# VectorE's order within an attention head: next keys' low part and turned probabilities ahead of the mLSTM weight sums

**Trace summary.** One profiled execution on the slowest core, in us unless ns is written; L12 is line 12 of the kernel. 1 busy time (PEld: TensorE's weight loads), 2 busy tenths in 40 slices (PEclk: granted clock), 3 DMA queues, 4 the chain that ended last, 5 costly groups with the idle time before them and its releaser, 6 DMA issues.

```text
span 430.6 us, 5119 instructions; the slowest of 8 cores (418.9 to 430.6 us)
## 1 busy us (share of the span) xinstructions
PE 409.0 (95%) x2019; PEld 333.9 (78%) x2019; DVE 275.2 (64%) x311; ACT 221.2 (51%) x257; POOL 99.1 (23%) x68
## 2 busy tenths in 40 slices
PE   6899979999999999699997999999999899999996
PEld 5688858888888888488886789998555688888895
DVE  2361333634898225975059688636675999999991
ACT  3366551610122433120488687426635898887760
POOL 4051041020202202487229434444000000000000
PEclk9999989999999999899999999999999999999999
DMA  7999650031111117211047554484867999999941
GB/s 182 246 296 335 207 190 13 2 97 49 50 49 49 50 49 245 77 70 50 0 146 234 206 191 158 165 321 147 290 242 249 312 319 345 342 322 312 354 185 49
DMA packets 22144, 77.45 MB, mean 180 GB/s; under 512 B 2756, under 2 KB 3156, under 8 KB 22120
## 3 DMA queue, kind: packets, MB, share of 16 engines
q1 hardware_dynamic: 21816, 76.77, 54.0%
q0 software_dynamic: 304, 0.35, 0.5%
HBM read 76.52 MB, written 0.52 MB: 179 GB/s over the span
## 4 chain that ended last, share of the span: by engine, by line
PE 71%; DVE 13%; DMA 9%; SPq 3%; issue 2%; ACT 2%; DVEq 0%
PE PS L429 6%; PE PS L430 6%; PE PS L431 6%; DMA W_raw<-w_slots 6%; PE PS L820 5%; PE PS L822 4%; PE PS L821 4%; DMA xT<-x_by_dim 4%; PE PS L443 3%; PE PS L444 3%; PE PS L442 3%; PE PS L687 3%; PE PS L694 3%; PE PS L689 3%; PE PS L688 3%; DVE W_lo L410 2%
## 5 line engine op out<-in xcount | busy, mean ns | idle before, releaser
L893 ACT ACTIVATE W_hi<-W_raw 128x1024 fp32r<-128x1024 f32 x113 | 117.1, 1058 | 82.0 <-PE PS L431 21.8
L410 DVE TENSOR_TENSOR W_lo<-W_raw,W_hi 128x1024 fp32r<-128x1024 f32 x84 | 100.0, 1241 | 33.9 <-ACT W_hi L893 33.3
L410 POOL TENSOR_TENSOR W_lo<-W_raw,W_hi 128x1024 fp32r<-128x1024 f32 x29 | 72.9, 2521 | 124.4 <-ACT W_hi L893 124.4
L429 PE MATMUL PS<-W_hi,actT_hi 128*128 128x512 f32 x128 | 50.6, 396 | 3.9 <-DVE em_col L1341 3.9
L430 PE MATMUL PS<-W_lo,actT_hi 128*128 128x512 f32 x128 | 50.6, 395 | 0.0
L431 PE MATMUL PS<-W_hi,actT_lo 128*128 128x512 f32 x128 | 50.5, 394 | 0.0
L820 PE MATMUL PS<-W_hi,h_hi 128*128 128x512 f32 (+1 forms) x96 | 36.6, 381 | 1.4 <-DVE W_lo L410 1.4
L822 PE MATMUL PS<-W_hi,h_lo 128*128 128x512 f32 (+1 forms) x96 | 35.9, 374 | 0.0
L821 PE MATMUL PS<-W_lo,h_hi 128*128 128x512 f32 (+1 forms) x96 | 35.7, 372 | 0.0
L429 PEld LDWEIGHTS PS<-W_hi,actT_hi 128*128 128x128 f32 x128 | 24.4, 191 | 10.1 <-DVE q_aug L1337 4.3
L488 PE MATMUL PS<-W_hi,actT_hi 128*128 128x512 f32 x64 | 25.3, 396 | 4.0 <-DVE actT_lo L1160 4.0
(11 more groups left out here) (249 smaller groups left out, 777.6 us busy)
## 6 DMA issues: line engine op xcount, KB each, us to landing
W_raw<-w_slots SPq DMA_DIRECT2D x125, 512.0 KB, 6.6
X<-x SPq DMA_DIRECT2D x8, 512.0 KB, 13.7
xT<-x_by_dim SPq DMA_DIRECT2D x7, 512.0 KB, 10.3
W_raw<-w_slots SPq DMA_DIRECT2D x2, 256.0 KB, 4.8
g_ffn_bc<-g_ffn SPq DMA_DIRECT2D x1, 512.0 KB, 4.6
x_own<-x SPq DMA_DIRECT2D x1, 512.0 KB, 7.2
G_raw<-w_gates SPq DMA_DIRECT2D x1, 448.0 KB, 8.8
xT<-x_by_dim SPq DMA_DIRECT2D x1, 384.0 KB, 5.6
```

The source lines that it names most:

```text
L410: return engine.tensor_tensor(lo, raw(n), hi.bitcast(F32), ALU.subtract)
L429: pe.matmul(PS[:, t, :], actT_hi[:, k, tok], hi[:, cols], start=k == 0, stop=False)
L893: act.activation(parts(n)[0], raw(n), ACT.Copy).then_inc(hi_set, 1)
```

**Old kernel.**

| what | value |
|---|---|
| time, median of 3 runs | 430.03 us (430.03 to 431.54) |
| profiled execution, time | 432.41 us |
| profiled execution, span of the slowest core (4) | 430.6 us |
| spans of the eight cores | 418.9 to 430.6 us |
| busy: PE, DVE, ACT, POOL | 95%, 64%, 51%, 23% of the span |
| granted TensorE clock, mean of core 4 | 0.992 |
| `wT` sums (L1399) in the heads | 8, 10.2 us together |
| `wT` mask additions (L1403) | 4, 3.2 us together |

**Computes.**

```python
def fox_attention(q, k, v, logf):          # 8 heads of 64
    c = cumsum(logf)
    s = q @ k.T * scale + c[..., :, None] - c[:, :, None, :]
    s = where(causal, s, -inf)
    return softmax(s) @ v
...
def mlstm_chunkwise(q, k, v, logi, logf):  # 4 heads of 128, 8 chunks of 128 tokens
    ...
    s = (q @ k.T) * exp(D - m_t)           # D from the gates alone, masked
    num = ... + s @ v
...
def hybrid_mixer(x, ...):
    h = rms_norm(x, g_mix)
    proj = h @ w_in
    ya = fox_attention(...); yb = head_layer_norm(mlstm_chunkwise(...)) * sigmoid(ob)
    return (sigmoid(ga) * (ya @ w_fox_out) + sigmoid(gb) * (yb @ w_mlstm_out)) @ w_o
x = x + hybrid_mixer(x, ...)
x = x + swiglu_ffn(x, ...)
```

**Change tried.** In each head VectorE did: maximum, weight sum (and mask addition in odd heads), output of the previous head (`y_out`), low part of the next keys (`keys_lo`), copy of the turned probabilities. It now does: maximum, low part of the next keys, output of the previous head, copy of the turned probabilities, weight sum and mask addition. The instructions and what each of them waits for are the same.

```diff
-            for h in range(FOX_HEADS):
-                dve.wait_ge(score_mm, h + 1)
-                dve.tensor_reduce(nmax[:, h:h + 1], banks(2, 2), AX_X, ALU.max, negate=True).then_inc(nmax_set, 1)
+            def weight_args(h):
 
                 j, half = divmod(h, 2)
                 part = slice(half * TT // 2, (half + 1) * TT // 2)
...
                 if half:
                     dve.wait_ge(w_arg, 3 * j + 2)
                     dve.tensor_tensor(wT[:, j, OWN, :], wT[:, j, OWN, :], mask_ml[:], ALU.add).then_inc(w_arg, 1)
+
+            for h in range(FOX_HEADS):
+                dve.wait_ge(score_mm, h + 1)
+                dve.tensor_reduce(nmax[:, h:h + 1], banks(2, 2), AX_X, ALU.max, negate=True).then_inc(nmax_set, 1)
+                if h + 1 < FOX_HEADS:
+                    keys_lo(h + 1)
                 if h:
                     y_out(h - 1)
-                if h + 1 < FOX_HEADS:
-                    keys_lo(h + 1)
                 dve.wait_ge(probT_mm, h + 1)
                 if h >= 2:
                     dve.wait_ge(y_mm, h - 1)
                 dve.tensor_copy(probT[:, h % 2].rearrange("p b q -> p (b q)"), banks(4, 2)).then_inc(probT_set, 1)
+                weight_args(h)
             y_out(FOX_HEADS - 1)
```

**Estimate beforehand.** The prediction took TensorE to set the pace through the eight heads. From 430.0 us it took off 2.6 us of waits and added 1.0 us of new ones, giving 428.4 us, between 427.0 and 430.2.

**After the run.** The edit cost 1.6% of the run time.

The changed kernel takes 437.8 us against 430.8 us for the kernel before in the same comparison: a ratio of 1.0163, with an interval of 1.0126 to 1.0200. It is slower by 7 us, and above the range of the prediction.

The account below looks back on a forecast made before the run.

Parts of the forecast that it names:

- TensorE's three waits for the low part of the keys (2.6 us): In the eight heads: the low part, moved straight after the maximum, starts early enough that all three waits go, -2.6 us.
- the stretch behind the heads: After the heads: TensorE has hardly any idle time there, so the net change from 430.0 to 428.4 us reaches the end.
- some 1.3 us of VectorE's work between copy and next maximum: In a settled head: 0.87 us slack plus 0.4 us late exponential start hide about 1.3 us, so settled heads come out even.
- the price of the sums in their new place: Between copy and next maximum: 0.96 and 0.29 us in a settled head; early heads get new waits, together 1.0 us.
- The slower case: Mask addition takes 2.37 us in two or three odd heads, each costing up to 2.5 us: about 433 us; chance slower 0.09.

**Why the prediction was wrong.**

**The main cause.** The moved weight sums collide with GpSimd. The sum (two inputs in SBUF, like the mask addition) takes 0.68 us and the mask addition 0.29 us by themselves. While GpSimd subtracts a weight slot (2.4 us) they are held, and then take 2.2 to 2.9 us on the slowest core. In the changed kernel the sum and GpSimd's subtraction hang on the same event, the end of the exponential, over two paths of about 2.3 us each, so that in four heads they start within 0.1 us of one another. The sum is held in six of eight heads and the mask addition in one more, 20.4 us for both groups on the slowest core, where 6.6 us is their own length. And now they stand between the copy of the turned probabilities and the next maximum, so the maximum, the exponential and TensorE's transposes come later: the later heads, which repeat evenly, take 7.5 to 7.8 us instead of 5.9 us. The heads as a whole, at their shortest on any core, grew from 58.7 to 65.1 us, the kernel by 7.0 us. Holding GpSimd's subtraction back until the sum and mask addition were done, with nothing else changed, brought the heads to 55.9 us and the time to 427.0 us, against 430.1 us for the kernel before in that comparison.

The Trainium skill states this rule on its page "SBUF — State Buffer", section "Who interferes with whom": a VectorE instruction with two inputs in SBUF contends with a GpSimd instruction that reads SBUF, and whichever comes second blocks until the first is done. The trace agrees: the sum that started 0.08 us behind GpSimd took 2.83 us, and with GpSimd held back each took 0.68 us. The same section says that a VectorE instruction with at most one input in SBUF does not contend, outside its 2-port modes. The trace agrees here as well: the maximum and the low part of the keys, with one input from PSUM and at most one from SBUF, took their usual 1.2 us beside GpSimd.

**Step by step.**

- That TensorE's three waits for the low part of the keys (2.6 us) would go was right: the changed kernel has none. Why they were there was only half seen. In one head a sum of 1.48 us and a mask addition of 2.37 us stood before the low part, but 0.68 and 0.29 us of that were work. With GpSimd's subtractions cut to 8 columns, the old order had none of these waits either, and its heads took 54.3 to 56.7 us against 54.7 to 56.5 us in the new one.
- That the stretch behind the heads would pass the change on to the end was right: 152.2 us before, 152.0 us after.
- That some 1.3 us of VectorE's work between copy and next maximum can be hidden in a later head is borne out for 0.97 us: with GpSimd held back, sum and mask addition (0.68 + 0.29 us) stood there, and TensorE had no wait for the exponential in the later heads. The full 1.3 us was not tested.
- The step that failed is the price of the sums in their new place. The prediction took 0.96 + 0.29 us for a later head, read in the old place, so that those heads came out even, left TensorE's wait for the exponential at 0.7 us, and added 1.0 us of new waits for the early heads together. In the new place it was 2.2 to 2.9 us for the sum, or 0.68 + 2.33 us, in every head from the second on, and TensorE's waits for the exponential came to 7.7 us. Even the 0.96 us was no own length: it is 0.68 us and a hold by the end of a subtraction that had begun at 257.99 and ran 2.36 us.
- The slower case was named, but wrongly placed: as mask additions of 2.37 us in two or three odd heads, for 433 us. It was the sums that were held, in six heads, and a mask addition in one. The trace of the kernel before had the mask addition once at 2.37 us and three times at 0.29 us, and the sum at 0.68 to 1.99 us. A spread like that for one shape calls for its cause before a price is taken from it. GpSimd's start relative to the sum's new start could have been worked out from that trace: a copy of the turned probabilities ran there from 263.60 to 264.83, a subtraction of GpSimd from 263.92 to 266.28, so a sum right behind the copy would have been held.

**Moving the low part alone** would not have saved the gain. With the sums and mask addition behind the low part but ahead of the copy, the heads took 60.6 to 62.5 us: in the second head sum and mask addition took 5.1 us together, TensorE stood idle for some 3 us, and its granted clock fell to 0.50 for 6 us. With the sums moved alone, the heads took 65.1 to 66.6 us, as in the whole change.

What stays open: how much of the gain with GpSimd held back (427.0 against 430.1 us) is owed to the new order, since the old order with GpSimd held back was not run. And TensorE's listed idle time before weight loads grew from 4.5 us to 10.2 us, 5.7 us of the 6.4 us on the core with the shorter heads; the last 0.7 us is not attributed.

**What to carry to other kernels.**

When one instruction shape has several durations in a profile, find what runs beside the long ones before using any of them as a price; a duration holds only for the place that it was read in. If VectorE instructions with two SBUF inputs move into a loop that TensorE waits for, work out when GpSimd's SBUF work starts relative to them, and see whether both hang on the same event, for then they meet every time. A semaphore wait that orders the two is cheap if GpSimd has slack, as here, where it turned a loss of 1.6% into a gain of 0.7% (interval 0.2 to 1.2%). And before an order is changed to get rid of a wait, see whether the instructions that stand in the way take only their own time: here the waits went in the old order too once nothing held them.

**What the runs showed of the hardware.**

The hold acts on short instructions as on long ones: the mask addition of 128x128 went from 0.29 us to 2.33 us, the sum of 128x512 from 0.68 us to 2.83 us. It is a wait of up to 2.2 us rather than a slower rate: on core 2 of the changed kernel the five sums that met a single subtraction of GpSimd (2.35 to 2.38 us) ended 0.54 to 0.56 us after its end, although they had begun 0.08 to 0.72 us after its start. The held mask addition ended 0.15 us after the subtraction's end.

A pause of TensorE can cost more than its length. In the changed kernel core 4 kept the full clock throughout the last heads and needed 65.1 us. Core 0 needed 66.4 us, and its windows show the granted clock fall to 0.50, which is 1.2 GHz, in and behind a stretch in which TensorE was mostly idle (window, its length in us; PE, weight loads, DVE, ACT and POOL busy, with counts; granted clock; DMA share, GB/s):

```profile
268.00:270.00 2.00, 1.41 (x13) 1.27 (x12) 2.00 (x2) 0.00 (x0) 0.43 (x1) 1.00 0.26 66
270.00:272.00 2.00, 0.60 (x3) 0.60 (x4) 0.46 (x3) 1.85 (x4) 0.00 (x0) 0.71 0.52 197
272.00:274.00 2.00, 2.00 (x11) 2.00 (x10) 0.59 (x1) 0.87 (x1) 1.05 (x1) 0.50 0.00 0
274.00:276.00 2.00, 2.00 (x20) 2.00 (x18) 1.97 (x3) 0.00 (x0) 1.31 (x1) 0.94 0.00 0
```

The eight transposes behind the pause took 1.97 us on core 0 and 1.09 us on core 4. The pause itself was as long on both, 1.99 and 2.01 us; why one core's clock fell and the other's did not is open.

Two cores of the kernel before show the same in their heads: 60.4 us instead of 58.7 us, on core 1 with a granted clock of 0.63 from 226 to 230 us, behind a window in which TensorE had been busy for 2.35 of 4 us. Core 4 had a window with 2.29 of 4 us, from 234 to 238 us, and its clock stayed at 1.00.
